# Moving conversions ahead of a norm and handing the S5 angles to GpSimd in a 12-stage decoder kernel

## The chip, the cores and the metric

One NeuronCore of a Trainium2 chip runs the whole program. The metric is device time in microseconds (us) for one execution; lower is better. The engines are named as the profile names them: PE (TensorE; PEld is its weight load), DVE (VectorE), ACT (ScalarE), POOL (GpSimd) and SP (SyncE, which here only issues DMAs).

## The reference

Two stacked models on a sequence of 256 tokens with 1024 channels, all in float32: a two-layer hybrid (gated linear attention, convolution, latent attention, cross attention to a memory), a final norm, and then a second two-layer block. The change lies in the first half of that second block. Cut to what matters:

```
h = rms_norm(first_block(x, mem, ...), norm_final)
# second block, layer 0
h = h + 0.5 * swiglu(rmsnorm(h, ffn1_norm), w_in, w_out)    # D_FF = 2816
u = rmsnorm(h, mix_norm)
# S5 mixer: 64 groups of 16 channels, 64 complex states each
dt = exp(log_dt); ab = exp((a_re + i a_im) * dt)            # per state
bu = einsum(u, b_bar);  x_t = ab * x_{t-1} + bu_t           # scan over 256 tokens
y = einsum(re x, c_re) - einsum(im x, c_im) + d_skip * u
h = h + gelu(y) * sigmoid(gelu(y) @ w_glu)
# then ffn2, shared keys and values, layer 1 (sparse attention)
```

## The kernel before

Every large matmul is made of three at reduced input width: a float32 weight tile `w_raw` (128x1024, a *unit*) is split by ACT into a rounded part `w_hi` and by DVE into the rest, `w_lo = w_raw - w_hi`. The activations are split in the same way, by `act_lift` and `dve_lift`, after PE has turned (transposed) pairs of 128-column blocks of `h`. PE then adds up hi*hi, lo*hi and hi*lo. Units live in a ring of six slots (`RING`): SP loads unit u+6 into a slot once DVE has converted unit u. `hi_parts(act, end)` and `lo_parts(dve, end)` convert all units up to `end` that are not yet converted. So a call placed later in an engine's program order delays PE, and through the ring also the loads.

Each engine runs its own instruction list in the order of the Python code; semaphores (`when(name)`, `done(...)`) tie the lists together. Nothing is reordered by a scheduler.

**First feed-forward (`ff0`, units u0 on).** It has 11 chunks of six units (four of `w_in`, two of `w_out`). `dve_final` multiplies `h` by the final norm's scale and gain (L1561), then ACT squares `h` for the feed-forward's norm (`act_squares`, L462), DVE takes the mean, ACT the root (L472), DVE finishes `rstd` (L477 to L484) and multiplies it by the final norm's (L1828, the event `ffn0.scale`). Only the SiLU (L1758) and the product behind it (L1841) need that scale; the matmuls don't. In the code before, the conversions of units u0+4 and u0+5 stand between the steps of this norm on both engines. In chunks 1 to 9 a table of *hooks* inserts S5 work at places (chunk, step): turning the S5 tables on PE, copying them out of PSUM on ACT, and on DVE at (8,4) and (9,4) `s5_angles` for blocks 0 and 1.

**The S5 tables.** POOL works through a long chain of its own beside the feed-forward (`pool_s5`; complex products at L2009 to L2011). At its end come `s5_angles` for blocks 2 and 3. An angle block is three instructions on 128x512: a product (L2207), a rounding (L2210) and a difference (L2212). ACT then turns all four blocks into cosine and sine (L2360, L2362, L2363; `act_s5`), loads the table for square roots (L490) and begins the norm `s5n` of the new `h`.

**The S5 head.** PE turns `h` in four pairs of blocks (L418, `s5x.turned0` to `3`; 0 and 1 just before the last group of feed-forward matmuls, 2 and 3 behind the last residual). Each pair is scaled by the gain into `uT` (two instructions a pair, L2413), all four by DVE: pairs 0 and 1 ahead of the last residual add, 2 and 3 behind `s5n.rstd`. Then 32 row transfers (`move_u`, L2494, 32 KB each) regroup `uT` in halves a = 0 and 1: half 0 needs pairs 0 and 1, half 1 needs pairs 2 and 3. SP, ACT and POOL each issue a share. Meanwhile DVE spreads `rstd` on a diagonal (L2424), PE turns that into a row (L2284), DVE copies it (L2426) and scales the regrouped rows (`scale_u4`, L2434), and PE starts the S5 loop (`drive`, L2293) over eight q. In each q, PE multiplies (L2293, L2313, L2322, L2303), DVE rotates and scans, POOL rotates back and ACT takes out y.

The counts of `move_u`: of half 0 SP issues 6, ACT 3, POOL 7; of half 1 SP 6, ACT 5, POOL 5. `U_DONE` holds the number awaited.

Of the kernel before, what the change touches and what calls it, by code (L numbers as in the profile page):

```python
# [12 lines left out]
ALU = mybir.AluOpType  # L13
# [45 lines left out]
RING = 6  # L59
# [25 lines left out]
class Book:  # L85
# [36 lines left out]
def build(nc, book, d, out, bias_rows):  # L122
    ctx = ExitStack()
    done, when = book.done, book.when
    with ctx:
# [1607 lines left out]
        def act_ffn(act, f, first=None, early=None, lifted=0, hooks={}, next_weights=True):  # L1733
# [3 lines left out]
            act_lift(act, f"ffx{f}", KT, ffn_gain(f), pairs=range(lifted, KT // 2))  # L1737
            hi_parts(act, u0 + 4 if f == 0 else u0 + RING)
            if lifted < 4:
                if f == 0:  # L1740
                    act_squares(act, "ffn0", lambda t: h[:, t, :], i, D, lambda t: f"final.h1{t}", [FFN_JUNK[f]])
                    hi_parts(act, u0 + 5)
                    act_root(act, "ffn0", i, 2)
                    hi_parts(act, u0 + RING)
                    nc.scalar.activation(ssq[:, 118:119], ident[:, 0:1], ACT.Silu).then_inc(*done("norm_act", "ffn0.silu_table"))
                else:
                    act_norm(act, f"ffn{f}", i, [FFN_AFTER[f] + ".h11"], [FFN_JUNK[f]])
                act.wait_ge(*when("ffn0.scale" if f == 0 else f"ffn{f}.rstd"))
# [62 lines left out]
        def dve_ffn(dve, f, first=None, early=None, lifted=0, hooks={}, next_lift=None, next_weights=True, lifted_hook=None):  # L1811
# [3 lines left out]
            if lifted_hook:  # L1815
                lo_parts(dve, u0 + 4)
                lifted_hook()
            if f:
                lo_parts(dve, u0 + RING)
            if lifted < 4:  # L1820
                dve_mean(dve, f"ffn{f}", i, 2, D, f"ffn{f}.sq1")
                if f == 0:
                    lo_parts(dve, u0 + 5)
                dve_rstd(dve, f"ffn{f}", i, 2)
                dve.wait_ge(*when(f"ffn{f}.rstd"))
            if f == 0:
                lo_parts(dve, u0 + RING)
                nc.vector.tensor_tensor(rstd[:, i:i + 2], rstd[:, i:i + 2], rstd[:, 20:22], ALU.mult  # L1828
                                        ).then_inc(*done("norm_dve", "ffn0.scale"))
                dve.wait_ge(*when("ffn0.scale"))  # L1830

# [140 lines left out]
        def pool_s5(pool):  # L1972
# [71 lines left out]

            for n in (2, 3):
                s5_angles(pool, nc.gpsimd, "s5_pool", n)
            pool.wait_ge(*when("ff0.o00"))
            for i in range(2):
                nc.gpsimd.memset(by_cos[i][:, :, :, 0:1], 0.0).then_inc(*done("s5_pool", f"s5.x0{i}"))
            move_u(pool, 0, U_MOVES[9:16], "s5v")  # L2050
            pool.wait_ge(*when("s5n.sq1"))
            nc.gpsimd.memset(coef, 0.0).then_inc(*done("s5_pool", "s5.coef0"))
            move_u(pool, 1, U_MOVES[11:16], "s5v")
            pool.wait_ge(*when("s5.bu1"))
# [144 lines left out]

        def s5_angles(eng, ops, sem, n):  # L2200
            js, c = slice(8 * n, 8 * n + 8), slice(2 * n, 2 * n + 2)
            t = s5_sin[:, c].rearrange("p q n -> p (q n)")
            k = s5_cos[:, c].rearrange("p q n -> p (q n)")
            eng.wait_ge(*when("s5.iota"))
            eng.wait_ge(*when("s5.Gt1"))
            eng.wait_ge(*when("s5.D01.o1"))
            ops.tensor_tensor(t.rearrange("p (j c) -> p j c", j=8), bc(s5_sT[:, 1, js], 2, NC4), bc(t_iota, 1, 8), ALU.mult  # L2207
                              ).then_inc(*done(sem, f"s5.turns{n}"))
            eng.wait_ge(*when(f"s5.turns{n}"))
            ops.tensor_scalar(k, t, MAGIC, MAGIC, ALU.add, ALU.subtract).then_inc(*done(sem, f"s5.round{n}"))  # L2210
            eng.wait_ge(*when(f"s5.round{n}"))
            ops.tensor_tensor(t, t, k, ALU.subtract).then_inc(*done(sem, f"s5.frac{n}"))  # L2212

# [142 lines left out]
        def act_s5(act):  # L2356
            act.wait_ge(*when("s5.frac1"))
            act.wait_ge(*when("s5.frac3"))
# [15 lines left out]

            move_u(act, 0, U_MOVES[6:9])
            for q in range(2):
                coefficients(q)
            move_u(act, 1, U_MOVES[6:11])
            for q in range(KT):
# [28 lines left out]
        def dve_turned(dve, f):  # L2408
            dve.wait_ge(lo_ready, ffn_first[0] + 66)
            dve.wait_ge(*when(f"s5x.turned{f}"))  # L2410
            for c in range(2):
# [4 lines left out]
                                        ).then_inc(*done("s5_dve", f"s5.uT{k}", frees=((f"s5x.turn{f}",) if c else ())))  # L2416

        def dve_s5(dve):
            dve_norm(dve, "s5n", 60)
            dve.wait_ge(*when("s5n.rstd"))  # L2420
            for f in (2, 3):
                dve_turned(dve, f)
            for t in range(T):
# [64 lines left out]
        U_MOVES = [(j, s) for j in range(4) for s in range(L4)]  # L2488
        U_DONE = ((16 * 9, 16 * 7), (16 * 11, 16 * 5))

        def move_u(eng, a, moves, load="s5u"):
            eng.wait_ge(*when(f"s5.uT{4 * a + 3}"))
            for j, s in moves:
                eng.dma_start(u_by_j[32 * s:32 * s + 32, a, j, :], u_by_s[32 * j:32 * j + 32, a, s, :]  # L2494
                              ).then_inc(loads[f"{load}{a}"], 16)

        def sp_s5(sp):
            sp.wait_ge(lo_ready, ffn_first[0] + 66)
            for a in range(2):
                move_u(sp, a, U_MOVES[0:6])  # L2500
            first = chunk_start("glu.0")
# [588 lines left out]
        def _(dve):  # L3090
            for l in range(DEPTH):
                dve_mem_kv(dve, l)
                if l == 0:
# [3 lines left out]
            dve_norm(dve, "final", 20)  # L3097
            dve_ffn(dve, 0, lifted=2, lifted_hook=lambda: dve_final(dve), next_lift=lambda: [dve_turned(dve, f) for f in range(2)],
                    hooks={S5_G[0]: lambda: dve_s5_skip(dve, 0), S5_G[1]: lambda: dve_s5_skip(dve, 1), (7, 5): lambda: dve_s5_zero(dve),
                           (8, 4): lambda: s5_angles(dve, nc.vector, "s5_dve", 0), (9, 4): lambda: s5_angles(dve, nc.vector, "s5_dve", 1)}, next_weights=False)  # L3100
            dve_s5(dve)
# [29 lines left out]
```

## Time and profile before

| | before |
|---|---|
| median of 3 runs | 1453.66 us (1453.15 to 1458.64) |
| the profiled execution, its own time | 1453.2 us |
| its span in the profile | 1451.2 us |
| PE busy | 1394.6 us (96%) |
| DVE busy | 856.5 us (59%) |
| ACT busy | 803.8 us (55%) |
| POOL busy | 331.3 us (23%) |
| share of the chain that ended last: PE, DVE, ACT, issue | 85%, 8%, 5%, 2% |

The span runs from the first to the last recorded instruction; 2.0 us of the execution lie around it. Busy shares are averages over stages with different limits: in the first feed-forward POOL is busy nearly all the time, though it has 23% of the span. The chain that ended last is followed back from the last instruction, at each step to what released it. A number in brackets behind a row of a timeline, as `[3.08 <-DVE w_lo L340]`, is the time that the engine had been idle before it, and what ended that.

### The profile page before, as it was taken

How to read it: one execution, taken by the hardware profiler on the slowest of the kernel's cores; microseconds unless marked ns; L12 is line 12 of the kernel's file. 1: busy time of each engine (PE TensorE's matmuls, PEld its weight loads, DVE VectorE, ACT ScalarE, POOL GpSimd, SP SyncE). 2: the span in 40 equal slices, each digit the busy share in tenths (PEclk: the TensorE clock that was granted, in tenths of full speed). 3: DMA queues.
4: the chain of work that ended last, by engine and by line, in shares of the span. 5: the costliest groups of instructions: out<-in, count | busy, mean ns of one | idle time of the engine just before them, and what ended most of it. 6: DMA issues, size and time to landing. Idle time of an engine off the chain costs nothing.

```text
span 1451.2 us, 22188 instructions
## 1 busy us (share of the span) xinstructions
PE 1394.6 (96%) x7421; PEld 1153.0 (79%) x7421; DVE 856.5 (59%) x1260; ACT 803.8 (55%) x1327; POOL 331.3 (23%) x370
## 2 busy tenths in 40 slices
PE   8998989999989999989999999999999999999998
PEld 6886878887767888778788888888888875788887
DVE  6537665446667556758665555555555678565553
ACT  7766466675665454433654444865444568454442
POOL 2011000012449999737500000010000015000000
PEclk9999999999999999978999999999999999999999
DMA  9532635530556555321776565577565410366561
GB/s 333 183 97 68 224 114 164 165 109 20 200 116 210 182 161 158 103 58 45 236 243 192 185 191 168 180 139 232 189 188 187 138 59 16 117 205 192 187 190 50
DMA packets 170878, 224.75 MB, mean 155 GB/s; under 512 B 14864, under 2 KB 114304, under 8 KB 170800
## 3 DMA queue, kind: packets, MB, share of 16 engines
q1 hardware_dynamic: 168032, 217.28, 47.4%
q0 software_dynamic: 2288, 6.15, 2.4%
q8 instruction: 48, 0.79, 0.2%
q10 hardware_dynamic: 480, 0.29, 0.1%
q14 instruction: 30, 0.25, 0.1%
HBM read 221.16 MB, written 1.44 MB: 153 GB/s over the span
## 4 chain that ended last, share of the span: by engine, by line
PE 85%; DVE 8%; ACT 5%; issue 2%; DMA 0%; POOL 0%; ACTq 0%; DVEq 0%
PE psum L1645 15%; PE psum L1633 10%; PE psum L1635 10%; PE psum L1634 10%; PE psum L392 8%; PE psum L394 8%; PE psum L393 8%; PE psum L418 2%; PE psum L530 2%; PE psum L2293 1%; PE psum L1672 1%; DVE w_lo L340 1%; ACT w_hi L332 1%; PE psum L539 1%; DVE arena L564 1%
## 5 line engine op out<-in xcount | busy, mean ns | idle before, releaser
L1852 DVE TENSOR_TENSOR w_lo<-w_raw,w_hi 128x1024 fp32r<-128x1024 f32 x216 | 280.5, 1301 | 274.5 <-ACT w_hi L1773 274.0
L1773 ACT ACTIVATE w_hi<-w_raw 128x1024 fp32r<-128x1024 f32 x216 | 228.7, 1060 | 310.3 <-PE psum L1635 219.0
L340 DVE TENSOR_TENSOR w_lo<-w_raw,w_hi 128x1024 fp32r<-128x1024 f32 (+5 forms) x191 | 225.7, 1206 | 121.4 <-ACT w_hi L332 120.1
L1633 PE MATMUL psum<-w_hi,x_hi 128*128 128x512 f32 x704 | 280.2, 398 | 5.3 <-DVE w_lo L340 4.0
L1635 PE MATMUL psum<-w_hi,x_lo 128*128 128x512 f32 x704 | 274.8, 390 | 0.0
L1634 PE MATMUL psum<-w_lo,x_hi 128*128 128x512 f32 x704 | 274.2, 390 | 0.0
L332 ACT ACTIVATE w_hi<-w_raw 128x1024 fp32r<-128x1024 f32 (+5 forms) x191 | 193.0, 1038 | 103.3 <-PE psum L394 60.4
L392 PE MATMUL psum<-w_hi,x_hi 128*128 128x512 f32 (+6 forms) x608 | 231.3, 380 | 4.4 <-DVE x_lo L2979 2.3
L394 PE MATMUL psum<-w_hi,x_lo 128*128 128x512 f32 (+6 forms) x608 | 226.0, 372 | 0.0
L393 PE MATMUL psum<-w_lo,x_hi 128*128 128x512 f32 (+6 forms) x608 | 225.7, 371 | 0.0
L1633 PEld LDWEIGHTS psum<-w_hi,x_hi 128*128 128x128 f32 x704 | 132.2, 188 | 32.9 <-issue 4.5
L1635 PEld LDWEIGHTS psum<-w_hi,x_lo 128*128 128x128 f32 x704 | 132.1, 188 | 28.4
L1634 PEld LDWEIGHTS psum<-w_lo,x_hi 128*128 128x128 f32 x704 | 132.4, 188 | 25.7
L392 PEld LDWEIGHTS psum<-w_hi,x_hi 128*128 128x128 f32 x608 | 114.8, 189 | 23.7 <-DVE x_lo L2979 2.6
L394 PEld LDWEIGHTS psum<-w_hi,x_lo 128*128 128x128 f32 x608 | 114.6, 188 | 19.5
L393 PEld LDWEIGHTS psum<-w_lo,x_hi 128*128 128x128 f32 x608 | 115.0, 189 | 17.6
L1645 PE MATMUL psum<-w_hi,f_hi 128*128 128x512 f32 x320 | 100.4, 395 | 2.2 <-DVE f_lo L1846 2.2
L1645 PE MATMUL psum<-w_lo,f_hi 128*128 128x512 f32 x320 | 99.5, 392 | 0.0
L1645 PE MATMUL psum<-w_hi,f_lo 128*128 128x512 f32 x320 | 99.1, 391 | 0.0
L600 POOL TENSOR_TENSOR arena<-arena,soft 128x256 f32<-128x256 f32 (+1 forms) x32 | 26.5, 827 | 239.8 <-DVE soft L588 239.8
L1645 PEld LDWEIGHTS psum<-w_hi,f_hi 128*128 128x128 f32 x320 | 59.3, 189 | 14.4 <-DVE f_lo L1846 2.6
L1645 PEld LDWEIGHTS psum<-w_hi,f_lo 128*128 128x128 f32 x320 | 60.5, 189 | 12.8
(418 smaller groups left out, 1810.6 us busy)
## 6 DMA issues: line engine op xcount, KB each, us to landing
w_raw<-in_ffn_w_in SPq DMA_DIRECT2D x352, 256.0 KB, 3.2
w_raw<-in_ffn_w_out SPq DMA_DIRECT2D x176, 256.0 KB, 2.9
w_raw<-in_w_in SPq DMA_DIRECT2D x88, 256.0 KB, 3.5
w_raw<-in_w_out SPq DMA_DIRECT2D x32, 256.0 KB, 3.9
w_raw<-in_w_kv SPq DMA_DIRECT2D x24, 256.0 KB, 2.9
w_raw<-in_mem_wk SPq DMA_DIRECT2D x16, 256.0 KB, 5.5
w_raw<-in_mem_wv SPq DMA_DIRECT2D x16, 256.0 KB, 5.0
w_raw<-in_mem_wq SPq DMA_DIRECT2D x16, 256.0 KB, 6.5
```

The source lines that it names most:

```text
L332: nc.scalar.activation(w_hi[:, s, 0:size(u)], w_raw[:, s, 0:size(u)], ACT.Copy).then_inc(hi_ready, 1)
L340: nc.vector.tensor_tensor(w_lo[:, s, 0:size(u)], w_raw[:, s, 0:size(u)], w_hi[:, s, 0:size(u)].bitcast(F32), ALU.subtract).then_inc(lo_rea ...
L392: nc.tensor.matmul(o, xh, whi, start=(k + i == x_first), stop=False)
L393: nc.tensor.matmul(o, xh, wlo, start=False, stop=False)
L394: last = nc.tensor.matmul(o, xl, whi, start=False, stop=(k + i == x_first + kts - 1))
L418: last = nc.tensor.transpose(psum[:, b, (2 * c + t) * P:(2 * c + t + 1) * P], src(t, 2 * f + c), ident[:])
L1633: nc.tensor.matmul(o, xh, whi, start=(kt == 0), stop=False)
L1634: nc.tensor.matmul(o, xh, wlo, start=False, stop=False)
L1635: last = nc.tensor.matmul(o, xl, whi, start=False, stop=(kt == KT - 1))
L1645: last = nc.tensor.matmul(psum[:, FF_ACC[2 * t + n], :], x, w[:, n * 512:(n + 1) * 512], start=(first and w is whi and x is xh), stop=Fals ...
L1773: nc.scalar.activation(w_hi[:, s, :], w_raw[:, s, :], ACT.Copy).then_inc(hi_ready, 1)
L1852: nc.vector.tensor_tensor(w_lo[:, s, :], w_raw[:, s, :], w_hi[:, s, :].bitcast(F32), ALU.subtract).then_inc(lo_ready, 1)
```

## The change

1. In `ff0`, ACT converts units u0+4 and u0+5 right behind its lifts, ahead of the squares, and DVE converts u0+4 right behind `dve_final` and u0+5 behind `ffn0.scale`.
2. The hooks (8,4) and (9,4) of DVE go; `pool_s5` does all four angle blocks on POOL.
3. In the S5 head DVE keeps pair 0 alone (ahead of the last residual). ACT takes pair 1 behind the table load and ahead of the squares, and pairs 2 and 3 behind the root, in new instructions (`act_turned_u`, an activation with the gain as its scale).
4. Of the row transfers of half 0 SP issues 7 and POOL 9, ACT none; of half 1 SP 4, ACT 8, POOL 4.

```
@@ act_ffn
-            hi_parts(act, u0 + 4 if f == 0 else u0 + RING)
+            hi_parts(act, u0 + RING)
             if lifted < 4:
                 if f == 0:
                     act_squares(act, "ffn0", ...)
-                    hi_parts(act, u0 + 5)
                     act_root(act, "ffn0", i, 2)
-                    hi_parts(act, u0 + RING)
...
@@ dve_ffn
                 lo_parts(dve, u0 + 4)
                 lifted_hook()
+                lo_parts(dve, u0 + 5)
...
                 dve_mean(dve, f"ffn{f}", i, 2, D, f"ffn{f}.sq1")
-                if f == 0:
-                    lo_parts(dve, u0 + 5)
                 dve_rstd(dve, f"ffn{f}", i, 2)
                 dve.wait_ge(*when(f"ffn{f}.rstd"))
             if f == 0:
-                lo_parts(dve, u0 + RING)
                 nc.vector.tensor_tensor(rstd[:, i:i + 2], rstd[:, i:i + 2], rstd[:, 20:22], ALU.mult
                                         ).then_inc(*done("norm_dve", "ffn0.scale"))
+                lo_parts(dve, u0 + RING)
...
@@ pool_s5
-            for n in (2, 3):
-                s5_angles(pool, nc.gpsimd, "s5_pool", n)
+            for n in range(4):
+                s5_angles(pool, n)
...
-            move_u(pool, 0, U_MOVES[9:16], "s5v")
+            move_u(pool, 0, U_MOVES[7:16], "s5v")
...
-            move_u(pool, 1, U_MOVES[11:16], "s5v")
+            move_u(pool, 1, U_MOVES[12:16], "s5v")
@@ act_s5
-            act.wait_ge(*when("s5.frac1"))
             act.wait_ge(*when("s5.frac3"))
...
             act_root_table(act, "s5n", ["final.table"])
+            act_turned_u(act, 1)
             act_norm(act, "s5n", 60, lambda t: f"ff0.h1{t}", ["s5.D31.o1"])
+            for f in (2, 3):
+                act_turned_u(act, f)
...
-            move_u(act, 0, U_MOVES[6:9])
             for q in range(2):
                 coefficients(q)
-            move_u(act, 1, U_MOVES[6:11])
+            move_u(act, 1, U_MOVES[4:12])
...
+        def act_turned_u(act, f):
+            act.wait_ge(lo_ready, ffn_first[0] + 66)
+            act.wait_ge(*when(f"s5x.turned{f}"))
+            for c in range(2):
+                k = 2 * f + c
+                nc.scalar.activation(uT[k].rearrange("p s c -> p c s"), bank(...)..., ACT.Copy,
+                                     scale=gcol["mix_norm0"][:, k:k + 1]).then_inc(...)
@@ dve_s5
-            for f in (2, 3):
-                dve_turned(dve, f)
@@ move_u
+            if a == 0:
+                eng.wait_ge(*when("s5.uT1"))
             eng.wait_ge(*when(f"s5.uT{4 * a + 3}"))
@@ sp_s5
-                move_u(sp, a, U_MOVES[0:6])
+                move_u(sp, a, U_MOVES[0:(7, 4)[a]])
@@ vector program
-                    next_lift=lambda: [dve_turned(dve, f) for f in range(2)],
+                    next_lift=lambda: dve_turned(dve, 0),
-                    (8, 4): lambda: s5_angles(dve, nc.vector, "s5_dve", 0), (9, 4): lambda: s5_angles(dve, nc.vector, "s5_dve", 1)
```

Line numbers of the kernel after are some lines lower or higher for the same statement.

DVE's list at the start of `ff0`, before; the first row is `dve_final`, `w_lo` rows are conversions (u0+4, then u0+5):

```order
L1561 SCALAR_TENSOR_TENSOR h<-h,rstd,arena 128x512 x4
L467 TENSOR_SCALAR var<-ssq 128x2
L340 TENSOR_TENSOR w_lo<-w_raw,w_hi 128x1024
L477 RECIPROCAL root_inv<-ssq 128x2
L480 TENSOR_TENSOR ssq<-root_inv 128x2
L482 SCALAR_TENSOR_TENSOR ssq<-ssq,var 128x2
L484 SCALAR_TENSOR_TENSOR rstd<-ssq,root_inv 128x2
L340 TENSOR_TENSOR w_lo<-w_raw,w_hi 128x1024
L1828 TENSOR_TENSOR rstd<-rstd 128x2
```

DVE's list at the same place, after:

```order
L1561 SCALAR_TENSOR_TENSOR h<-h,rstd,arena 128x512 x4
L340 TENSOR_TENSOR w_lo<-w_raw,w_hi 128x1024
L467 TENSOR_SCALAR var<-ssq 128x2
L477 RECIPROCAL root_inv<-ssq 128x2
L480 TENSOR_TENSOR ssq<-root_inv 128x2
L482 SCALAR_TENSOR_TENSOR ssq<-ssq,var 128x2
L484 SCALAR_TENSOR_TENSOR rstd<-ssq,root_inv 128x2
L1824 TENSOR_TENSOR rstd<-rstd 128x2
L340 TENSOR_TENSOR w_lo<-w_raw,w_hi 128x1024
```

The first conversion moved ahead of the mean, the second behind the scale.

ACT's list between the feed-forward and the S5 loop, before; `arena` in the first three rows is the angles with their cosine and sine, `w_raw<-w_raw` the row transfers:

```order
L2360 ACTIVATE arena<-arena 128x2048
L2362 ACTIVATE arena<-arena,gain 128x2048
L2363 ACTIVATE arena<-arena 128x2048
L490 ACT_TABLE_LOAD
L490 ACTIVATE ssq<-ident 128x1
L462 ACTIVATE arena,ssq<-h 128x1024 x2
L472 ACTIVATE ssq<-var 128x2
L2494 DMA w_raw<-w_raw 32x256 x3
L2372 ACTIVATE arena<-arena 128x4x63 x2
L2494 DMA w_raw<-w_raw 32x256 x5
```

ACT's list at the same place, after:

```order
L2354 ACTIVATE arena<-arena 128x2048
L2356 ACTIVATE arena<-arena,gain 128x2048
L2357 ACTIVATE arena<-arena 128x2048
L490 ACT_TABLE_LOAD
L490 ACTIVATE ssq<-ident 128x1
L2419 ACTIVATE w_raw<-psum,gain 128x64x4 x2
L462 ACTIVATE arena,ssq<-h 128x1024 x2
L472 ACTIVATE ssq<-var 128x2
L2419 ACTIVATE w_raw<-psum,gain 128x64x4 x4
L2369 ACTIVATE arena<-arena 128x4x63 x2
L2500 DMA w_raw<-w_raw 32x256 x8
```

Six scalings (L2419) joined ACT's list, two of them ahead of the squares, and its transfers of half 0 left it.

POOL's list at the end of its S5 chain, after; each run of three rows is an angle block (before, there are two such runs, and 7 and 5 transfers):

```order
L2202 TENSOR_TENSOR arena<-arena,root_inv 128x512
L2205 TENSOR_SCALAR arena<-arena 128x512
L2207 TENSOR_TENSOR arena<-arena 128x512
L2046 MEMSET f_silu 128x8
L2046 MEMSET f_hid 128x8
L2500 DMA w_raw<-w_raw 32x256 x9
L2049 MEMSET arena 128x512
L2500 DMA w_raw<-w_raw 32x256 x4
```

Two more angle blocks stand ahead of everything that POOL does for the S5 head.

## Rows read from the trace of the kernel before

**Rows 1.** The page: PE's busy time, its share, instructions.

```profile
PE 1394.6 (96%) x7421; PEld 1153.0 (79%) x7421; DVE 856.5 (59%) x1260; ACT 803.8 (55%) x1327; POOL 331.3 (23%) x370
```

**Rows 2.** Timeline of PE, rows behind a wait: start, duration, line, operation.

```profile
435.93 0.47 PE L1633 MATMUL psum<-w_hi,x_hi 128*128 128x512 f32 x1 [3.08 <-DVE w_lo L340]
447.96 0.63 PE L2162 MATMUL psum<-ident,arena 128*128 128x128 f32 x4 [1.14 <-ACT arena L2168]
...
601.36 0.83 PE L1645 MATMUL psum<-w_hi,f_hi 128*128 128x512 f32 x2 [2.22 <-DVE f_lo L1846]
...
633.42 1.09 PE L418 MATMUL psum<-ident,h 128*128 128x128 f32 x8 [1.08 <-DVE h L1903]
638.33 0.47 PE L2284 MATMUL psum<-arena,gain 128*32 128x32 f32 x16 [3.82 <-DVE arena L2424]
```

**Rows 3.** Timeline of DVE at the feed-forward's start.

```profile
429.25 3.08 DVE L1561 SCALAR_TENSOR_TENSOR h<-h,rstd,arena 128x512 f32<-128x512 f32 x4
...
434.49 1.29 DVE L340 TENSOR_TENSOR w_lo<-w_raw,w_hi 128x1024 fp32r<-128x1024 f32 x1 [0.78 <-ACT w_hi L332]
```

**Rows 4.** Timeline of ACT there: the second square, the first SiLU.

```profile
432.36 1.06 ACT L462 ACTIVATE arena<-h 128x1024 f32<-128x1024 f32 x1
...
440.32 0.84 ACT L1758 ACTIVATE f_silu<-psum,rstd 128x256 f32<-128x256 f32 x2 [3.31 <-DVE rstd L1828]
```

**Rows 5.** The chain that ended last, in order of time: start, duration, piece.

```profile
485.87 5.44 PE psum L1645 x24
...
601.36 7.35 PE psum L1645 x24
```

**Rows 6.** Timeline of DVE: the first angle block, the conversions behind it.

```profile
590.09 1.53 DVE L2207 TENSOR_TENSOR arena<-arena,root_inv 128x512 f32<-128x512 f32 x1
...
594.43 6.28 DVE L1852 TENSOR_TENSOR w_lo<-w_raw,w_hi 128x1024 fp32r<-128x1024 f32 x3
```

**Rows 7.** Timeline of POOL: angle blocks 2 and 3, and what follows.

```profile
599.70 1.91 POOL L2207 TENSOR_TENSOR arena<-arena,root_inv 128x512 f32<-128x512 f32 x1
...
605.82 1.05 POOL L2207 TENSOR_TENSOR arena<-arena,root_inv 128x512 f32<-128x512 f32 x1
...
608.97 1.44 POOL L2212 TENSOR_TENSOR arena<-arena 128x512 f32<-128x512 f32 x1
...
633.13 3.58 POOL L2494 DMA_DIRECT2D w_raw<-w_raw  x7 [5.56 <-DVE w_raw L2413]
```

**Rows 8.** Timeline of ACT from the cosine table to the norm's second square.

```profile
623.77 1.91 ACT L2360 ACTIVATE arena<-arena 128x2048 f32<-128x2048 f32 x1
...
630.95 1.05 ACT L462 ACTIVATE arena<-h 128x1024 f32<-128x1024 f32 x1
...
633.39 1.06 ACT L462 ACTIVATE arena<-h 128x1024 f32<-128x1024 f32 x1 [1.31 <-DVE h L1903]
```

**Rows 9.** Timeline of DVE in the S5 head: pairs 0 and 1, pairs 2 and 3, scaling.

```profile
630.73 2.11 DVE L2413 TENSOR_SCALAR w_raw<-psum,gain 128x256 f32<-128x256 f32 x4
...
635.82 2.07 DVE L2413 TENSOR_SCALAR w_raw<-psum,gain 128x256 f32<-128x256 f32 x4
...
639.13 1.43 DVE L2434 TENSOR_TENSOR w_raw<-w_raw,arena 128x256 f32<-128x256 f32 x4
```

**Rows 10.** DMA issues from 625 to 650 us: count, KB each, us to landing.

```profile
w_raw<-w_raw POOLq DMA_DIRECT2D x12, 32.0 KB, 1.9
```

**Rows 11.** Windows: length, busy us (instructions) by engine, PE's granted clock, DMA.

```profile
636.00:638.00 2.00, 0.00 (x0) 0.00 (x0) 2.00 (x6) 0.71 (x2) 1.25 (x3) 0.50 0.58 149
...
662.00:664.00 2.00, 2.00 (x22) 1.55 (x18) 1.27 (x2) 1.94 (x4) 0.55 (x1) 0.67 0.00 0
```

**Rows 12.** The chain again: one drive of the S5 loop, at either clock.

```profile
654.97 3.61 PE psum L2293 x16
...
668.03 1.93 PE psum L2293 x16
```

More of the change, by code:

```diff
@@ L2198, in pe_s5_g, with s5_angles @@
             last.then_inc(*done("s5_pe", f"s5.G{h2}"))
-        def s5_angles(eng, ops, sem, n):
+        def s5_angles(pool, n):
             js, c = slice(8 * n, 8 * n + 8), slice(2 * n, 2 * n + 2)
@@ L2203, in s5_angles @@
             k = s5_cos[:, c].rearrange("p q n -> p (q n)")
[L2204 to L2212, printed above, removed]
+            pool.wait_ge(*when("s5.Gt1"))
+            nc.gpsimd.tensor_tensor(t.rearrange("p (j c) -> p j c", j=8), bc(s5_sT[:, 1, js], 2, NC4), bc(t_iota, 1, 8), ALU.mult
+                              ).then_inc(*done("s5_pool", f"s5.turns{n}"))
+            pool.wait_ge(*when(f"s5.turns{n}"))
+            nc.gpsimd.tensor_scalar(k, t, MAGIC, MAGIC, ALU.add, ALU.subtract).then_inc(*done("s5_pool", f"s5.round{n}"))
+            pool.wait_ge(*when(f"s5.round{n}"))
+            nc.gpsimd.tensor_tensor(t, t, k, ALU.subtract).then_inc(*done("s5_pool", f"s5.frac{n}"))
         def act_s5_gout(act, h2):
@@ L2416, in dve_turned @@
                                         ).then_inc(*done("s5_dve", f"s5.uT{k}", frees=((f"s5x.turn{f}",) if c else ())))
+        def act_turned_u(act, f):
[3 more added lines that the diff above has]
+                k = 2 * f + c
+                nc.scalar.activation(uT[k].rearrange("p s c -> p c s"),
+                                     bank(f"s5x.turn{f}")[:, c * SEQ:(c + 1) * SEQ].rearrange("p (c s) -> p c s", s=L4),
+                                     ACT.Copy, scale=gcol["mix_norm0"][:, k:k + 1]
+                                     ).then_inc(*done("s5_act", f"s5.uT{k}", frees=((f"s5x.turn{f}",) if c else ())))
         def dve_s5(dve):
@@ L2488, in build @@
         U_MOVES = [(j, s) for j in range(4) for s in range(L4)]
-        U_DONE = ((16 * 9, 16 * 7), (16 * 11, 16 * 5))
+        U_DONE = ((16 * 7, 16 * 9), (16 * 12, 16 * 4))
         def move_u(eng, a, moves, load="s5u"):
+            if a == 0:
+                eng.wait_ge(*when("s5.uT1"))
             eng.wait_ge(*when(f"s5.uT{4 * a + 3}"))
@@ L3097, in _ @@
             dve_norm(dve, "final", 20)
-            dve_ffn(dve, 0, lifted=2, lifted_hook=lambda: dve_final(dve), next_lift=lambda: [dve_turned(dve, f) for f in range(2)],
-                    hooks={S5_G[0]: lambda: dve_s5_skip(dve, 0), S5_G[1]: lambda: dve_s5_skip(dve, 1), (7, 5): lambda: dve_s5_zero(dve),
-                           (8, 4): lambda: s5_angles(dve, nc.vector, "s5_dve", 0), (9, 4): lambda: s5_angles(dve, nc.vector, "s5_dve", 1)}, next_weights=False)
+            dve_ffn(dve, 0, lifted=2, lifted_hook=lambda: dve_final(dve), next_lift=lambda: dve_turned(dve, 0),
+                    hooks={S5_G[0]: lambda: dve_s5_skip(dve, 0), S5_G[1]: lambda: dve_s5_skip(dve, 1), (7, 5): lambda: dve_s5_zero(dve)}, next_weights=False)
             dve_s5(dve)
```

## The prediction, made before the changed kernel ran

> **What bounds the kernel now.** I read the page first: PE is busy for 96% of the span [rows 1], so the program is bound by its matmuls, and a change of order elsewhere can win only where PE waits, or where it runs at its lower clock. So the next view is PE's timeline, for rows with idle time before them. Around the change there are five. At the start of the feed-forward PE waits 3.08 us for a converted unit and, a little later, 1.14 us for a copy by ACT; at 601 us it waits 2.22 us for DVE; at the S5 head 1.08 us for the last residual and 3.82 us for the norm's diagonal [rows 2]. The reader should see that these five stand at three places, and that PE is full in between. Then I asked of each place what the engine named was doing, in the timelines of DVE, ACT and POOL [rows 3, 4, 6 to 9], and what the clock did [rows 5, 11, 12].
>
> **Part 1, the feed-forward's start.** PE had finished unit u0+3 at 435.93 - 3.08 = 432.85 us. The conversion of u0+4 started only at 434.49 [rows 3], because ACT's half of it stood behind the squares. Now ACT converts it ahead of them (it sits idle before the squares, waiting for `dve_final`), and DVE takes it when `dve_final` ends at 429.25 + 3.08 = 432.33. With the 1.29 us of the same instruction it ends near 433.6: PE waits about 0.8 us in place of 3.08. The norm gains too. The second square still ends near 433.5 [rows 4]. From there the mean, root and `rstd` cost about 1.3 us without a conversion in their midst (in the S5 head, from 633.39 + 1.06 [rows 8] to 635.82 [rows 9]), so the scale is ready near 435.2 and the first SiLU starts there rather than at 440.32 [rows 4], 5 us earlier. The chain through ACT (SiLU, six conversions, two copies) sets the second wait, which ended at 447.96 [rows 2]; moved 5 us it would end near 443, while PE, at 432.85 + 0.8 with three units of about 2.7 us and two sets of transposes, arrives near 442.8. I take 4.7 us for PE from here on. The hooks don't eat it: PE waits for POOL nowhere in the feed-forward.
>
> **Part 2, the angles leave DVE.** Block 0 holds DVE from 590.09 to 594.51, and the three conversions behind it are late [rows 6]. That is the wait of 2.22 us at 601.36 [rows 2]. Behind the wait 24 matmuls take 7.35 us where the same 24 take 5.44 elsewhere [rows 5], since part of them runs at the clock's lower level of 1.2 GHz. Removing the block gives PE 2.2 + 1.9 = 4.1 us. No other wait stands ready there: PE is full on either side. Block 1, on DVE at 608 us, made nobody wait: 0.
>
> Together PE would end the feed-forward 4.7 + 4.1 = 8.8 us earlier: its last group ended at 633.42 - 1.08 = 632.3 with the residual behind it, now near 623.5.
>
> **What is late next: POOL.** POOL's own chain is tied to neither. It starts at the second square, which does not move, and has nothing to wait for until its angles, which start at 599.70 [rows 7]. Before, it was done at 608.97 + 1.44 = 610.41 [rows 7], 13.4 us ahead of ACT's use at 623.77 [rows 8], and I price the two added blocks against that. Block 2 took 6.1 us (599.70 to 605.82), block 3 4.6 us (605.82 to 610.41) [rows 7]: the same instructions, the first time while DVE was catching up with its conversions. Four at the dear price end at 624.1, four at the cheap one at 618.1; two of each, the pair as measured twice, at 621.1. DVE no longer catches up, and toward the end of the feed-forward has few conversions left, so I lean to the cheap end: 4 x 4.75 = 19.0, end near 618.7. The spare 13.4 us lose 8.3 for the blocks and 8.8 for PE's gain: ACT, which would be ready for the angles at 615.0, waits 3.7 us for POOL. PE's 8.8 us are partly given back here.
>
> One rule speaks against the move. POOL's product takes 1.05 us where it runs undisturbed, the same instruction on DVE 1.53 beside a busy POOL; the rows show no doubling [rows 6, 7]. The Trainium skill, "GPSIMD Engine Reference", section "Engine selection", says that elementwise work belongs on VectorE, GpSimd being about twice as slow with two inputs and roughly equal with one. By it an estimate for a block would be up to twice DVE's 4.4 us, and the four would end near 635. POOL's own rows for the whole block decide for 19 us.
>
> **Part 3, the S5 head.** All of it now counts from the last angle, P = 618.7. ACT needs 630.95 - 623.77 = 7.2 us for absolute value, cosine, sine and table [rows 8]. Then pair 1 on ACT: not in this trace; below stands 0.8 us (two activations of the same size take 0.84 for SiLU [rows 4]), above 1.05 (half of DVE's 2.11 for four [rows 9]); I take 0.95. So half 0 may move at P + 8.2 = 626.9; before it was at 630.73 + 2.11 = 632.84. POOL's seven issues took 3.58 us, 0.51 each, from 0.3 us behind that [rows 7]; nine put the last at + 4.4, and with 1.9 to land [rows 10] half 0 is complete 6.3 us behind its scaling: P + 14.5 = 633.2. SP gets one more issue only, ACT's three go. The norm runs beside it: squares 2.3 us, `rstd` 1.3, diagonal, row and copy 1.3 (what is left of 635.82 to 639.13 without pairs 2 and 3 [rows 9]), done at P + 13.1. It needs no longer wait for the last residual, near 624. So the transfers end last, by 1.4 us, and `scale_u4` starts at 633.2 in place of 639.13 [rows 9]. That is 5.9 us earlier, and PE's drive with it.
>
> Pairs 2 and 3 on ACT (2 us) and its eight issues of half 1 (5 to 6.5 us) come to an end near 642, and DVE asks for half 1 some 9 us behind `scale_u4`, near 642: at par. If late by 1 us it costs nothing, as DVE waits for PE in those rounds anyway. Only if ACT is late by more would y wait: its first copy is 15 us behind.
>
> From the drive on, nothing else changes: the loop, and everything behind it, moves as one. Sum: 639.13 - 633.2 = 5.9 us. Profiled execution 1453.2 - 5.9 = 1447.3. It lies 0.46 us under the median, so for a median I give **1447.8 us**, 0.4% less.
>
> **The clock.** PE's clock was at 0.50 in the window after the wait of 3.82 us and came back in the window from 662 [rows 11]; a drive costs 3.61 us at the low level and 1.93 at the high one [rows 12]. PE will now idle longer ahead of the drive (from about 625 to 632, and again to 633.7), so it will be low again. I take the return at the same place of the program. The Trainium skill, "TensorE: Matmul & The Clock Gate", section "HAM oscillation", says that each idle stretch of this sort is paid again by cold matmuls behind it; the trace agrees with one such stretch. The longer idle adds none.
>
> **Rivals.**
> - *POOL is no bound* (chance 0.17). Blocks of 4.0 us or less, or a POOL chain that ends sooner since DVE disturbs it less. Then ACT goes at 615 to 616.5 and the time before the last residual is the limit: 8 to 9.5 us gained, 1444.2 to 1445.7. For it: POOL's 1.05 us products. Against: no block under 4.6.
> - *POOL stays disturbed* (0.13). Blocks of 5.4 us and more: P = 621.3 to 624.1, gain 0.5 to 3.3 us: 1450.4 to 1453.2.
> - *The clock stays low* (0.08), the other side. If the longer idle delays its return, each further round pays at least 1.7 us [rows 12]. From four extra rounds on the kernel is slower than before (5.9 - 6.8); all five rounds that ran fast give 5.9 - 8.4 for the drives alone, about 1456, and with the other matmuls of a round doubled too, 1461. Against: the return came in the midst of the same work.
> - *The transfers don't end last* or the change does nothing at the head: half 0 lands in 5 us; within the main case (1.4 us).
>
> **How the numbers follow.** The main case (P from 617.5 to 621.2, gain 3.4 to 7.1; 1446.5 to 1450.3) has 0.62. Its own range stands inside the wide one. The 8-in-10 range takes in most of the first and second rival and 1.5 us either way for where the clock returns: 1443.0 to 1452.5. A measurement of this kernel can tell from no change about 0.5%, 7.3 us. Faster than that needs P under 617.3, or the clock: 0.24. Slower by 7.3 us needs the clock's rival in full: 0.04. Between: 0.72.
>
> **What the profile after would show.** The wait at 435.93 under 1 us; none at 601; POOL's last angle near 618.7, ACT's absolute value directly behind it with idle time released by POOL; the feed-forward's last matmul near 623.5; `scale_u4` near 633.2, last released by a transfer; and PE's clock low from about 628 to 657. I am wrong if ACT's absolute value follows its own `x_hi` copy without a wait, or if the clock's low stretch differs in length by over 4 us.

## The result, and the profile after

| | before | after |
|---|---|---|
| median | 1454.01 us, 20 runs (1451.99 to 1458.64) | 1452.07 us, 20 runs (1448.86 to 1455.68) |
| ratio, 95% interval | | 0.9983 [0.9975, 0.9991] |
| profiled execution, its own time | 1453.2 us | 1452.72 us |
| its span | 1451.2 us | 1451.0 us |
| forecast | | 1447.8 us, range 1443.0 to 1452.5 |

The kernel became 0.17% faster (2.5 us), which is less than the 0.5% that the prediction called clear. The time lies inside the wide range, at its upper end, but outside the main case (1446.5 to 1450.3): the gain is less than half of the 5.9 us forecast.

How the two traces are compared: the profile of after reaches the start of `dve_final` at 431.30 us, that of before at 429.25 [rows 3]. The 2 us arise far ahead of any changed line, in a stretch at 340 to 360 us where PE's granted clock was 0.91 in the execution of before and 0.74 in that of after. So I count from the start of `dve_final`, and call that distance t. `scale_u4` starts at t = 209.88 before [rows 9] and at 207.48 after: 2.4 us earlier, as timed.

PE's timeline after, rows behind a wait (start, duration, line, operation, idle time before); the last row is that of before for the same instruction as the row above it:

```profile
435.66 0.47 PE L1633 MATMUL psum<-w_hi,x_hi 128*128 128x512 f32 x1 [0.77 <-DVE w_lo L340]
...
440.35 0.50 PE L1633 MATMUL psum<-w_hi,x_hi 128*128 128x512 f32 x1 [1.68 <-DVE w_lo L340]
...
447.92 0.63 PE L2159 MATMUL psum<-ident,arena 128*128 128x128 f32 x4 [0.90 <-ACT arena L2165]
...
628.94 1.09 PE L418 MATMUL psum<-ident,h 128*128 128x128 f32 x8 [0.79 <-DVE h L1900]
634.77 0.47 PE L2279 MATMUL psum<-arena,gain 128*32 128x32 f32 x16 [4.73 <-DVE arena L2428]
639.26 4.96 PE L2288 MATMUL psum<-w_raw,arena 128*128 128x64 f32 x22 [4.02 <-DVE w_raw L2438]
...
639.61 7.09 PE L2293 MATMUL psum<-w_raw,arena 128*128 128x64 f32 x32 [0.81 <-DVE w_raw L2434]
```

Against [rows 2]: the wait of 3.08 us is 0.77, as forecast, but a wait of 1.68 stands behind it. The wait at 601 is gone. The feed-forward's last group ends at 628.94 - 0.79 = 628.15, t = 196.85; before it was 632.34, t = 203.09. PE gained 6.2 us here, not 8.8. Ahead of the S5 loop it now idles 4.02 us behind the row's matmuls, where it was 0.81 before.

DVE at the feed-forward's start, after:

```profile
431.30 3.08 DVE L1561 SCALAR_TENSOR_TENSOR h<-h,rstd,arena 128x512 f32<-128x512 f32 x4
434.31 1.21 DVE L340 TENSOR_TENSOR w_lo<-w_raw,w_hi 128x1024 fp32r<-128x1024 f32 x1
...
436.24 0.54 DVE L480 TENSOR_TENSOR ssq<-root_inv 128x2 f32<-128x2 f32 x1
436.82 0.98 DVE L482 SCALAR_TENSOR_TENSOR ssq<-ssq,var 128x2 f32<-128x2 f32 x1
...
438.03 1.12 DVE L1824 TENSOR_TENSOR rstd<-rstd 128x2 f32<-128x2 f32 x1
439.08 1.21 DVE L340 TENSOR_TENSOR w_lo<-w_raw,w_hi 128x1024 fp32r<-128x1024 f32 x1
```

Three of the norm's steps on two numbers a partition take 0.54, 0.98 and 1.12 us. In the S5 head the first two take 0.16 each; the third, the multiplication by the final norm's scale, is not made there. POOL begins its complex products at 435.70, beside them.

POOL's four angle blocks, after (the first row of each, the rounding of the first, the last row of the last), and its transfers:

```profile
601.57 1.91 POOL L2202 TENSOR_TENSOR arena<-arena,root_inv 128x512 f32<-128x512 f32 x1
603.57 2.80 POOL L2205 TENSOR_SCALAR arena<-arena 128x512 f32<-128x512 f32 x1
...
608.06 1.05 POOL L2202 TENSOR_TENSOR arena<-arena,root_inv 128x512 f32<-128x512 f32 x1
...
613.51 1.04 POOL L2202 TENSOR_TENSOR arena<-arena,root_inv 128x512 f32<-128x512 f32 x1
...
617.90 1.05 POOL L2202 TENSOR_TENSOR arena<-arena,root_inv 128x512 f32<-128x512 f32 x1
...
621.05 1.29 POOL L2207 TENSOR_TENSOR arena<-arena 128x512 f32<-128x512 f32 x1
...
631.30 4.55 POOL L2500 DMA_DIRECT2D w_raw<-w_raw  x9 [7.90 <-ACT w_raw L2419]
```

From start to start the blocks take 6.5, 5.45 and 4.4 us, the last 4.4: 20.8 us, where 19.0 was forecast. ACT behind them, then DVE:

```profile
622.38 1.92 ACT L2354 ACTIVATE arena<-arena 128x2048 f32<-128x2048 f32 x1 [2.67 <-POOL arena L2207]
...
629.56 1.14 ACT L2419 ACTIVATE w_raw<-psum,gain 128x256 f32<-128x256 f32 x2
```

```profile
635.31 0.22 DVE L2430 COPY arena<-psum 128x64 f32<-128x64 f32 x1 [0.69 <-PE psum L2279]
638.78 1.43 DVE L2438 TENSOR_TENSOR w_raw<-w_raw,arena 128x256 f32<-128x256 f32 x4 [3.24 <-DMA w_raw<-w_raw]
```

ACT waits 2.67 us for POOL, pair 1 is scaled at 630.70, and the norm's row is copied at 635.53. DVE then idles 3.24 us for a transfer. The chain that ended last, in order of time, names the same pieces:

```profile
629.65 1.06 ACT w_raw L2419 x2
631.30 4.05 POOL w_raw L2500 x8
635.35 3.30 DMA w_raw<-w_raw
639.26 7.09 PE psum L2288 x32
```

The ninth transfer takes 3.30 us to land, where the median before was 1.9 [rows 10]. That is most of what the head lost: from the release to `scale_u4` it took 8.1 us where 6.3 was forecast.

### The profile page after: what moved, and what is told of

It is laid out like the page before. It is cut to its first block, busy times and chain, and to the rows that moved or that the text cites. A ratio compares the mean times of both kernels' runs of the same rounds, so it can differ in the third digit from the quotient of the medians.

```text
span 1451.0 us, 22202 instructions
## 1 busy us (share of the span) xinstructions
PE 1395.0 (96%) x7421; PEld 1154.6 (80%) x7421; DVE 847.4 (58%) x1248; ACT 807.3 (56%) x1333; POOL 340.4 (23%) x377
## 4 chain that ended last, share of the span: by engine, by line
PE 74%; POOL 13%; DVE 6%; ACT 4%; issue 2%; DMA 0%; POOLq 0%; ACTq 0%; DVEq 0%
PE psum L1645 11%; PE psum L1633 8%; PE psum L1635 8%; PE psum L1634 8%; PE psum L392 8%; PE psum L394 8%; PE psum L393 8%; POOL arena L2008 4%; POOL arena L2006 3%; POOL arena L2007 3%; PE psum L418 2%; PE psum L530 2%; PE psum L2288 1%; DVE w_lo L340 1%; PE psum L1672 1%
## 5 line engine op out<-in xcount | busy, mean ns | idle before, releaser
L1645 PEld LDWEIGHTS psum<-w_lo,f_hi 128*128 128x128 f32 x320 | 60.1, 188 | 12.6
```

The lines of the kernel that those rows point to most:

```text
L1645: last = nc.tensor.matmul(psum[:, FF_ACC[2 * t + n], :], x, w[:, n * 512:(n + 1) * 512], start=(first and w is whi and x is xh), stop=Fals ...
```

## The experiments

The column t is the start of `scale_u4`, counted from `dve_final`; "release" is the end of pair 1's scaling, from which half 0 may move, and "between" the distance from there to `scale_u4`. Each t comes from one profiled execution of its kernel. Code that an edit does not touch differed between these executions too, by up to 1.8 us; where that enters a comparison it is said.

| kernel | ratio to before, 95% | release t | `scale_u4` t | between |
|---|---|---|---|---|
| before | | 203.59 | 209.88 | 6.3 |
| after | 0.9983 [0.9975, 0.9991] | 199.40 | 207.48 | 8.1 |
| `conv_alone` | 0.9988 [0.9975, 1.0001] | 201.82 | 208.11 | 6.3 |
| `angles_alone` | 0.9969 [0.9953, 0.9985] | 199.45 | 206.08 | 6.6 |
| `head_alone` | 1.0000 [0.9986, 1.0013] | 201.43 | 209.60 | 8.2 |
| `no_conv` | 0.9984 [0.9973, 0.9996] | 200.28 | 208.07 | 7.8 |
| `split_acts` | 0.9984 [0.9969, 0.9999] | 197.63 | 205.19 | 7.6 |
| `half1_later` | 0.9981 [0.9968, 0.9995] | 199.46 | 207.04 | 7.6 |
| `three_blocks` | 0.9966 [0.9952, 0.9981] | 196.99 | 205.08 | 8.1 |
| `three_blocks_split` | 0.9958 [0.9944, 0.9972] | 196.75 | 204.31 | 7.6 |
| `early_pe` | 0.9967 [0.9955, 0.9979] | 199.32 | 205.86 | 6.5 |
| `held_row` | 0.9982 [0.9972, 0.9991] | 199.28 | 206.85 | 7.6 |
| `quiet_norm` | 0.9992 [0.9980, 1.0003] | 199.13 | 207.23 | 8.1 |
| `three_early` | 0.9955 [0.9942, 0.9968] | 196.70 | 203.40 | 6.7 |

**One part at a time.** `conv_alone` is before with part 1 of the change, `angles_alone` before with part 2, `head_alone` before with parts 3 and 4.

> The kernel before with the conversions of the feed-forward's start moved (part 1) and nothing else. D is the time from the start of dve_final (L1561) to the first scaling of the regrouped rows (L2434): 209.9 us before, 207.5 after. If PE's gain at the start (2.1 us in the trace after, once its later start is taken off) travels with PE to the S5 head, D is 207.8 and the time 2.1 us lower, since POOL has 13.4 us to spare here; the wait at the first angle block stays. Rival: the gain is lost again in the DVE angle block or the norm: D 209.9, no change.

> The kernel before with all four angle blocks on POOL and nothing else: S5 head as before, transfers as before. If POOL's end (189 us behind dve_final's start) sets ACT's start and the old head has no late transfer, D is 209.9 - 3.4 = 206.5 and the time 3.4 us lower: more than the whole change gave. Rival: the old head needs the new division of the pairs, and D stays above 207.5, the time at most 2 us lower.

> The kernel before with the new S5 head alone (pairs on ACT, transfers reassigned), conversions and angles as before. If the transfers of half 0 end 8.1 us behind the scaling of pair 1, as in the trace after, and that scaling ends 1 us sooner than before, D is near 211 and the time about 1 us higher: the head costs. Rival (my prediction's term of 6.3 us): D 208.9, the time 1 us lower.

Part 1 alone moves the last residual and `scale_u4` by 1.8 us, not 4.7. Part 2 alone moves the last residual by 4.15 us (4.1 forecast), of which 3.8 reach `scale_u4`, since POOL is late by 1.48 us. Parts 3 and 4 alone seem to release half 0 earlier by 2.2 us and to lose 1.9 of them before `scale_u4`. But 1.6 of the 2.2 are not theirs. Behind the wait for the first angle block, which was 2.23 us here and 2.22 before, the 24 matmuls took 5.75 us, where before they took 7.35 [rows 5]:

```profile
604.78 5.75 PE psum L1645 x24
```

PE's granted clock in this stretch was 1.00 in `head_alone`; before it was 0.50 at 602 to 604 us. So the low clock behind this wait came in one execution and not in the other, although nothing was changed there. Counted from the start of ACT's absolute value, the new head released half 0 only 0.6 us earlier than the old one and started `scale_u4` 1.3 us later: alone it costs time, as the first expectation had it. By t the angles alone are worth more than the whole change (206.08 against 207.48); the intervals of the two ratios overlap.

**The change without part 1.** `no_conv` is after with the conversions where they were.

> The kernel after without part 1 (conversions between the steps of the norm again). If POOL's angles set ACT's start, PE's gain at the feed-forward's start is worth nothing: D 207.5 as in the kernel after, with ACT's wait for POOL down from 2.7 to about 0.6 us. Rival: part 1 carries the gain, and D rises by 2.1 to 209.6.

`scale_u4` starts 0.6 us later than in after, and POOL's last angle ends 0.9 us later (t = 191.90 against 191.04). ACT still waits for POOL, 1.42 us instead of 2.67: while that is so, an earlier PE shortens nothing.

**The division of the transfers.** `split_acts` gives three of half 0 back to ACT, behind pair 1:

```
             act_turned_u(act, 1)
+            move_u(act, 0, U_MOVES[6:9])
             act_norm(act, "s5n", ...)
-            move_u(pool, 0, U_MOVES[7:16], "s5v")
+            move_u(pool, 0, U_MOVES[9:16], "s5v")
```

> The kernel after, with the transfers of half 0 divided as before (SP 6, ACT 3, POOL 7), ACT's three issued right behind its scaling of pair 1. If the length of POOL's queue sets the end, the last issue comes 1 us sooner and D falls from 207.5 to about 206.5, although the norm behind ACT's issues ends 1.9 us later (it has 3.2 to spare). Rival: what delays the last landing is the crowd of transfers, whoever issues them: D stays at 207.5 or rises.

`half1_later` holds half 1 until `scale_u4` has begun (`eng.wait_ge(*when("s5.us0"))` ahead of its issues).

> The kernel after, with all transfers of half 1 held back until the first scaling of half 0 has run (s5.us0). If the last landing of half 0 took 3.3 us in place of 1.9 because transfers of half 1 run beside it, it now takes 1.9 and D falls by 1.4 to 206.1; DVE's later scaling of half 1 then waits for its rows some 2 to 3 us, in rounds that PE bounds anyway. Rival: the landing is long by itself, D stays 207.5 and only half 1 gets late.

With six, three and seven issues every transfer of half 0 landed within 2.5 us, and half 0 was complete 5.5 us behind its release. But ACT's three issues delay the norm behind them, so the row now ended last (the 7.6 in the table). Of the 2.3 us by which `scale_u4` starts earlier than in after, 1.8 are not the division's: POOL's last angle ended at t = 189.25 instead of 191.04, in code that is the same in both. Holding half 1 back brought 0.4 us, and POOL's ninth transfer still took 2.8 us to land: half 1 accounts for 0.5 of its excess of 1.4 at most.

**Three blocks on POOL.** `three_blocks` is after with block 1 on DVE again, at (9,4); `three_blocks_split` adds the division of `split_acts`.

> The kernel after, with angle block 1 back on DVE at hook (9,4), where in the kernel before it made nobody wait; POOL keeps three. POOL ends about 4.4 us sooner, behind ACT no more: ACT's wait of 2.67 us for POOL goes, D falls by 2.7 to 204.8. Rival: DVE's block there delays a conversion and PE waits up to 2.2 us, with a slow clock behind it, as at (8,4): D 207 or more.

> three_blocks and split_acts together. If POOL's end and the transfers are two links of one chain, the gains add: 2.7 + 1.0, D 203.8, the time about 6 us under the kernel before. Rival: with ACT free sooner, the last residual (PE's end) limits, and split adds nothing: D 204.8.

With one block fewer ACT no longer waits for POOL. Release comes 2.4 us earlier, and so does `scale_u4`.

**The packet among the transfers.** In after, one more packet stands in the DMA's record, while the ninth transfer is under way. The record for 634.59 to 634.65 us (SP's seventh issue) and for 635.55 to 636.05 (queue, kind: packets, MB, share of 16 engines; issues: count, KB, us to landing):

```profile
w_raw<-w_raw SPq DMA_DIRECT2D x1, 32.0 KB, 3.9
```

```profile
q8 instruction: 1, 0.02, 18.4%
...
w_raw<-w_raw POOLq DMA_DIRECT2D x1, 32.0 KB, 3.3
```

The packet on q8 held one of the sixteen DMA engines for 0.184 x 16 x 0.5 = 1.5 us; by the same sum it was 1.0 to 1.7 us in the other kernels here. All other transfers of half 0 landed within 2.2 us. In every kernel so far with seven and nine issues this packet fell before half 0 was complete; in those with six, three and seven it came behind. So either the packet delays the transfers, or two queues are too deep with seven and nine. Three more kernels separate the two. `early_pe` is after with work for PE in its idle time, 24 small float32 matmuls (48 in the profile's count):

```
             b = take(pe, "A", "s5.rowb")
+            for _ in range(24):
+                nc.tensor.matmul(psum[0:32, b, 0:32], ident[:, 0:32], ident[:, 0:32],
+                                 start=True, stop=True)
```

> The kernel after, with 24 small matmuls (32 columns of the identity, into the bank of the row, which the row's own matmuls overwrite) put on PE between the turning of pairs 2 and 3 and the row's matmuls, where PE idles 4.7 us. In the traces so far one packet of queue q8, kind instruction, 0.02 MB, begins 0.8 to 1.4 us behind the start of the row's matmuls, and where half 0 is still moving then (the kernel after: 204.3 us from dve_final's start, release at 199.4) SP's seventh and POOL's ninth transfer take 3.9 and 3.3 us to land instead of 1.8 to 2.4. Theory 1, the packet delays them, and it belongs to PE's instructions: with 48 more instructions ahead the packet comes before the transfers, near 197 to 200; all sixteen land within 2.5 us of their issue, half 0 is complete some 6.0 us behind its release, and scale_u4 starts 205.4 us from dve_final's start instead of 207.5; about 2 us less than after, near 1450. Theory 2, seven and nine issues on two queues are simply too many for them: the last two stay at 3.3 to 3.9 us and scale_u4 at 207.5, wherever the packet is.

`held_row` instead has PE wait, at the same place, for both semaphores of half 0.

> The kernel after, with PE's row matmuls held until half 0 has landed. Theory 1 (the instruction packet behind the row's matmuls delays the transfers): the packet now comes after half 0; all sixteen land within 2.5 us, half 0 is complete near 205.4 us from dve_final's start, and the row, its copy and scale_u4's start follow 1.4 us behind, near 206.9. Theory 2 (too many issues on two queues): the seventh and the ninth still take 3.3 to 3.9 us, half 0 is complete near 207.4, scale_u4 starts near 208.8.

`early_pe`, PE's timeline, and the DMA's record for 630.41 to 630.91 us, for 634.90 to 634.95 (SP's seventh) and for 635.64 to 635.70 (POOL's ninth is the second of the two):

```profile
630.24 1.71 PE L2276 MATMUL psum<-ident 128*32 128x32 f32 x48
635.05 0.45 PE L2281 MATMUL psum<-arena,gain 128*32 128x32 f32 x16 [3.10 <-DVE arena L2430]
```

```profile
q8 instruction: 1, 0.02, 15.9%
```

```profile
w_raw<-w_raw SPq DMA_DIRECT2D x1, 32.0 KB, 2.2
```

```profile
w_raw<-w_raw POOLq DMA_DIRECT2D x2, 32.0 KB, 1.8
```

The packet now comes with the small matmuls, at t = 198.75 instead of 204.25, before the first transfer. All sixteen land within 2.2 us, by queues as deep as before, and `scale_u4` starts at 205.86. In `held_row` the packet came at t = 207.25, half 0 landed within 2.2 us as well, and three of half 1 took 3.5 to 3.8 us instead. So the packet follows PE's place in its program, and transfers that are under way with it land late. The depth of the queues is refuted.

`three_early` is `three_blocks` with the 24 matmuls.

> The kernel after, with angle block 1 on DVE as before (blocks 0, 2 and 3 on POOL), and with the 24 small matmuls ahead of the row. Theory 1 (instruction packet): with three blocks half 0 was released at 197.0 us from dve_final's start and scale_u4 waited for a transfer until 205.1, 8.1 us behind; without the packet among the transfers it starts 6.0 us behind, near 203.0, about 4.5 us earlier than in the kernel after; time near 1448.5, ratio to before 0.9955. Theory 2 (queues too deep): 205.1 as in the same kernel without the small matmuls, 1450.

The packet came at t = 198.75 again, here among the first transfers, since half 0 was released at 196.70: SP's third and fourth took 3.1 and 3.2 us, the last ones 2.2 and less, so the delay was over before the last. `scale_u4` starts at 203.40, 4.1 us earlier than in after and 6.5 earlier than before. Its ratio of 0.9955 is the lowest of all, no different from `three_blocks_split` within the intervals.

**POOL's start moved.** `quiet_norm` is after with `pool.wait_ge(*when("ffn0.scale"))` in place of `ffn0.sq1` ahead of POOL's chain.

> The kernel after, with POOL's S5 chain started by the feed-forward's scale instead of the second square. Theory 1 (part 1 came out small since the five small steps of the norm on DVE, 0.15 to 1.1 us each, run beside POOL's first rotations, which stretch them): the steps take 1.3 us in all, the first SiLU starts some 2 us earlier (near 5.9 us from dve_final's start instead of 7.9), and PE's second wait of 1.68 us shrinks to under 0.5; POOL starts 1.8 us later and, being what ACT waits for at the angles, sets scale_u4 up to 2 us later (208.5 to 209.5) unless it is disturbed less. Theory 2 (the steps are slow of themselves or through the conversion beside them): SiLU stays at 7.9, PE's wait stays, and POOL is later by 3 us.

Its DVE timeline, then the one wait of PE behind the first:

```profile
435.47 0.16 DVE L480 TENSOR_TENSOR ssq<-root_inv 128x2 f32<-128x2 f32 x1
435.67 0.16 DVE L482 SCALAR_TENSOR_TENSOR ssq<-ssq,var 128x2 f32<-128x2 f32 x1
...
438.46 8.15 DVE L340 TENSOR_TENSOR w_lo<-w_raw,w_hi 128x1024 fp32r<-128x1024 f32 x4
```

```profile
450.84 1.19 PE L1645 MATMUL psum<-w_hi,f_hi 128*128 128x512 f32 x2 [2.73 <-DVE f_lo L1843]
```

Without POOL beside them the steps take 0.16 us, and the first SiLU starts at t = 6.13 instead of 7.89. The wait of 1.68 us is gone. But the four conversions behind take 8.15 us (6.66 in after), and PE waits 2.73 us for `f_lo` in their place. Nothing is won: the matmuls behind this wait start at t = 20.31 and in after at 20.18. PE's clock was then low (0.50 from 452 to 454 us, where after had 1.00), which is most of the reason why the last residual starts at t = 198.5 in `quiet_norm` and at 196.9 in after. I had not expected that POOL would then end at the same t as in after (190.8 against 191.0), although it had started later; why it caught up was not shown.

## Why the prediction was right or wrong, step by step

| step | forecast | measured |
|---|---|---|
| part 1: PE earlier by | 4.7 us | 1.8 (`conv_alone`) |
| part 2: PE earlier by | 4.1 | 4.15 (`angles_alone`) |
| four angle blocks | 19.0 | 20.8 |
| ACT waits for POOL | 3.7 | 2.67 |
| last angle to release | 8.2 | 8.4 |
| last angle to the norm's row | 13.1 | 13.2 |
| release to `scale_u4` | 6.3 | 8.1 |
| `scale_u4` earlier by | 5.9 | 2.4 |

**The mechanism held.** POOL became what ACT waits for, PE's gain was partly given back there, and the transfers ended last at the head. That the time still fell inside the wide range is luck: it lies where the rival "POOL stays disturbed" was put (1450.4 to 1453.2), whose blocks of 5.4 us and more did not come on average (5.2), and the rest of the miss stands in a term that no rival had. Of the 3.5 us by which the sum misses, 1.6 lie in the time of the last angle (t = 191.04 where 618.7 - 429.25 = 189.45 was forecast), 0.2 in ACT's way to the release, and 1.7 to 1.8 behind the release. So two steps failed, with nearly equal shares.

**The step that failed most is "half 0 is complete 6.3 us behind its scaling": it took 8.1 to `scale_u4`.** Issue and landing were priced nearly right for transfers that move undisturbed: `early_pe` has 6.5. What the sum missed is the packet of 1.5 us, which belongs to PE's program and fell into the transfers once these moved against it: the ninth took 3.30 us to land, not 1.9. In before it came at t = 210.5, behind half 0. The Trainium skill, "Runtime: NRT & Kernel Launch", section "Instruction fetch mechanics", says that each sequencer refills its instructions over a DMA queue of its own, in blocks of 16 KiB, and that crossing a block's boundary is mostly hidden. The trace agrees on the block (48 packets on q8 with 0.79 MB, 16.5 KB each). That PE itself waited for such a block no row here shows. But the block was not hidden from the other queues: it cost 1.6 us between after and `early_pe`, and the measurement decides.

**The second step that failed is the price of the angle blocks: "I lean to the cheap end: 4 x 4.75 = 19.0" was too cheap.** They took 20.8 us: two blocks ran at 6.5 and 5.45 us, two at 4.4. I had argued that DVE no longer catches up; but it was still busy with conversions for 65% of the first two blocks, and for 16 to 20% of the last two. Windows after: length, busy us (instructions) by engine in the order PE, PEld, DVE, ACT, POOL, then PE's clock and the DMA:

```profile
601.57:608.06 6.49, 6.49 (x31) 5.36 (x30) 4.22 (x5) 2.83 (x3) 6.31 (x3) 1.00 0.01 3
608.06:613.51 5.45, 5.45 (x28) 4.49 (x27) 3.56 (x3) 1.90 (x3) 5.27 (x4) 1.00 0.00 0
613.51:617.90 4.39, 4.39 (x21) 3.65 (x20) 0.88 (x2) 0.84 (x2) 4.22 (x4) 1.00 0.00 0
617.90:622.34 4.44, 4.44 (x23) 3.67 (x22) 0.69 (x1) 0.60 (x1) 4.27 (x4) 1.00 0.00 0
```

That DVE's share sets POOL's price follows from these rows by argument. Against a simple rule speaks that block 3 of before took 4.6 us beside a DVE busy for 70%. No run took DVE's work away to show it. The prediction also compared unlike rows when it saw no doubling: it set POOL's product of 1.05 us, undisturbed, against DVE's of 1.53 beside a busy POOL. The same product in block 1 of before took DVE 0.68 us, so at their fastest POOL needs 1.5 times as long.

**Part 1 was mis-sized too.** Two terms failed. First, I priced `rstd` at 1.3 us from the S5 head, where POOL is idle; here POOL starts beside it, and `quiet_norm` shows that this is what stretched the steps. The Trainium skill, "GPSIMD Engine Reference", section "Key points", says that POOL shares its interfaces to SBUF with DVE and that DVE's instructions with two SBUF inputs contend; the trace agrees, with 0.16 us alone and 0.54 to 1.12 beside POOL. Second, and this matters more, the step "The chain through ACT ... sets the second wait" failed. In `quiet_norm` the norm ran as I had priced it: the first SiLU started 4.9 us earlier than before (t = 6.13 against 11.07), and the wait for ACT's copy was gone. Yet PE was then held for 2.73 us by `f_lo`, which stands in DVE's list behind the conversions, and the matmuls behind it started at t = 20.31, 2.0 us earlier than before (22.27) and no earlier than in after (20.18). I had put no price on DVE's own list. The 4.7 us were also more than there was to win: before, PE waited 3.08, 0.49, 0.45 and 1.14 us up to 447.96, together 5.16, and 0.8 were to stay, so 4.4 at most. All this made little difference to the end, as `no_conv` shows.

**The clock.** In after it came back at the same place of the program as before, as forecast: it was at 0.50 until 662 and 0.74 in the window behind, some 24 us from the start of `scale_u4` in both [rows 11]. The low stretch lasted some 27 us before and 31 after, a difference just under the 4 us that would have counted against me.

```profile
660.00:662.00 2.00, 2.00 (x28) 1.55 (x24) 1.33 (x3) 0.95 (x3) 0.47 (x1) 0.50 0.00 0
662.00:664.00 2.00, 2.00 (x19) 1.67 (x17) 1.03 (x2) 1.82 (x3) 0.90 (x1) 0.74 0.00 0
```

That these two agree is in part luck. Of the fourteen kernels, four have the return some 24 us from `scale_u4` and ten at 14 to 17 us, among them `conv_alone` and `angles_alone`, whose S5 head is that of before. One profile of each cannot tell whether the kernel or the execution decides it. Two kernels show what one round of the loop at the high level gives back. Here are two successive drives, the same two in both, first in after, then in `three_blocks_split`, whose clock was back 16 us from `scale_u4`:

```profile
654.55 3.68 PE L2288 MATMUL psum<-w_raw,arena 128*128 128x64 f32 x16
...
663.02 2.00 PE L2288 MATMUL psum<-w_raw,arena 128*128 128x64 f32 x16
```

```profile
650.03 2.10 PE L2290 MATMUL psum<-w_raw,arena 128*128 128x64 f32 x16
...
654.72 2.00 PE L2290 MATMUL psum<-w_raw,arena 128*128 128x64 f32 x16
```

From start to start it is 8.47 us and 4.69: 3.8 us for the round, of which the drive has 1.6, near my price of 1.7 for it; the rest lies in the other matmuls. But 2.0 of the 3.8 are lost again where the loop ends. From `scale_u4` to the first matmul of the stage behind the loop it took 53.22 us in after and 51.41 in `three_blocks_split`. In `three_early` the clock was back even sooner, 14 us from `scale_u4`, but it fell a second time near the loop's end, and the distance was 53.07:

```profile
648.00:650.00 2.00, 2.00 (x26) 1.83 (x22) 2.00 (x3) 0.68 (x2) 2.00 (x2) 0.78 0.00 0
...
686.00:688.00 2.00, 2.00 (x21) 1.55 (x20) 0.53 (x1) 1.97 (x4) 0.73 (x1) 0.50 0.64 210
```

**What stays open.** Behind the S5 loop the same code takes 757.4 to 761.3 us in the profiled executions of these kernels (`held_row` and `three_early` the two ends). That is why `three_early`, 4.1 us ahead of after at `scale_u4`, has a profiled span of 1448.9 us against 1451.0, and why the distances, not the spans, carry the argument. Whether the small matmuls shift something there too, by moving every later packet, wasn't tried.

## What to carry to other kernels

Price an instruction on DVE or POOL by a row in which the other engine is as busy as it will be, not by the cheapest row. Before moving short transfers onto the critical path, look up which packets of kind instruction stand nearby: here they followed PE's program, and a few instructions in its idle time moved one out of the way. When an added engine becomes the limit, a part that only makes others earlier brings nothing until that limit is moved. And before crediting an edit with an earlier start, look whether the code ahead of it ran alike in both executions.

## What the runs showed that I had not expected

- A packet of 16.5 KB on q8 held one DMA engine for 1.5 us in after, and the two transfers of 32 KB that it delayed landed after 3.3 and 3.9 us instead of 1.8 to 2.2. 24 small matmuls in PE's idle time (1.71 us) moved it by 5.5 us and took 1.6 us off the critical path.
- DVE steps on 128x2 take 0.16 us alone and up to 1.12 beside POOL's products; four 128x1024 conversions in a row took 5.01 us (before), 6.66 (after) and 8.15 (`quiet_norm`), with POOL at other places of its chain beside them.
- The same three-instruction angle block took POOL 4.4 to 6.5 us.
- Behind the same wait of PE, 2.2 us long, 24 matmuls met the low clock in one execution (7.35 us) and not in another (5.75 us).
